# Transposing the normed rows by transfers, and search steps with output buffers of their own

### What does this kernel compute?

```python
# per core: s = 2048 rows, d = 1024
z = x @ w_in
(b_gate, c_gate, u, q, k, v, qi, ki, wi, gates) = split(z)
y_a = b_gate * causal_depthwise_conv(c_gate * u, conv_w)
ki = layer_norm(ki, idx_k_norm_g, idx_k_norm_b)
# score[t, s] = sum_h wi[t, h] * relu(qi[t, h] . ki[s]), causal; the 256 best s of each t are kept
y_b = dsa_sparse_attention(q, k, v, qi, ki, wi)
g = sigmoid(gates)
mix = (g_a * (y_a @ w_branch[0]) + g_b * (y_b @ w_branch[1])) @ w_o
h = layer_norm(ALPHA * x + mix, ln1_g, ln1_b)
ff = square(relu(h @ w_up)) @ w_down          # 1024 -> 4096 -> 1024
out = layer_norm(ALPHA * h + ff, ln2_g, ln2_b)
```

### What does the change do?

The transposing matmuls of unit "hT" and their evictions are gone; SyncE issues a transposing transfer from `nbt` to `hT` for each tile, with two semaphores in turn. The search steps write to two byte buffers, `spill`, and the wait for the mask transfer moves from the first search step to the mask's own instruction. `spill1` shares memory with `dturn`, so search steps and the turning of the denominators wait for each other on VectorE; `spill0` shares memory with one of the four gate buffers `sgr` of the merge, whose load now also waits for the last search step. The planner's tables are new, and the order of every engine with them.

```diff
--- before.py
+++ after.py
@@ -6,6 +6,7 @@
 
 F32 = mybir.dt.float32
 BF16 = mybir.dt.bfloat16
+BYTE = mybir.dt.uint8
 ALU = mybir.AluOpType
 AF = mybir.ActivationFunctionType
 AX = mybir.AxisListType
@@ -431,12 +432,10 @@
         _, i, it = u
         n = 128 * (i + 1)
         after = [("pool", ("bis", i, it - 1)), ("dve", ("range", i))]
-        if it == 0 and i >= 4:
-            after.append(("sp", ("mk", i - 2)))
         part("dve" if i % 2 else "act", 0.15 + n / 960 if i % 2 else 0.30 + n / 1200, after)
         part("pool", 1.2 if it < NIT - 1 else 1.7, [("dve" if i % 2 else "act", u)])
     elif kind == "mask":
-        part("dve", 0.3 + 0.6 * 0.128 * (u[1] + 1), [("pool", ("bis", u[1], NIT - 1))])
+        part("dve", 0.3 + 0.6 * 0.128 * (u[1] + 1), [("pool", ("bis", u[1], NIT - 1)), ("sp", ("mk", u[1] - 2) if u[1] > 3 else ("mk", -1))])
     elif kind == "mk":
         i = u[1]
         m = i // 4
@@ -505,7 +504,7 @@
         elif q == 2:
             after += all_on("dve", at_all("sc", [2]))
         elif q < 4:
-            after.append(("pe", ("ixb", 7, 3, 3)))
+            after += [("pe", ("ixb", 7, 3, 3)), ("act", ("bis", 14, NIT - 1))]
         part("sp", 0.55, after, lag=2.0, mb=0.28)
     elif kind == "pp":
         dc, m = u[1:]
@@ -527,10 +526,9 @@
         part("pool", 2.45, [("act", ("ln", u[1]))])
         part("sp", 0.55, [("pool", u)], lag=2.0, mb=0.5)
     elif kind == "nb":
-        part("act", 1.03, [("pool", ("lh", u[1])), ("pe", ("hT", u[1] - 2))] + all_on("pe", merge_all(["pp"], [0])))
+        part("act", 1.03, [("pool", ("lh", u[1])), ("sp", ("hT", u[1] - 2))] + all_on("pe", merge_all(["pp"], [0])))
     elif kind == "hT":
-        part("pe", 0.5, [("act", ("nb", u[1]))], take=[u])
-        part("any", evict_us(1024, 2), [("pe", u)], frees=[u])
+        part("sp", 0.6, [("act", ("nb", u[1]))], lag=3.0, mb=0.35)
     elif kind == "wup":
         n = u[1]
         part("sp", 0.55, all_on("pe", wup_after(n)) + all_on("pool", pre_all("w_up")), lag=2.0, mb=0.56)
@@ -544,7 +542,7 @@
         part("sp", 0.2, all_on("pool", [("lh", t) for t in range(NT)]), lag=2.0, mb=1.0)
     elif kind == "up":
         _, g, f = u
-        part("pe", 8 * mm(512), [("sp", ("wup", g * 8 + f // 4)), ("pe", ("down", g - 1, 2))] + [("any", ("hT", 4 * g + t)) for t in range(4)], take=[u])
+        part("pe", 8 * mm(512), [("sp", ("wup", g * 8 + f // 4)), ("pe", ("down", g - 1, 2))] + [("sp", ("hT", 4 * g + t)) for t in range(4)], take=[u])
         n = g * NF + f
         part("act", act_us(512), [("pe", u), ("dve", ("up", (n - 3) // NF, (n - 3) % NF))] + (all_on("pe", merge_all(["pp"])) if n < 3 else []), frees=[u])
         part("dve", 0.42, [("act", u)] + ([("pe", ("down", g - 1, t)) for t in range(4)] if g else all_on("pool", merge_all(["pp"]))))
@@ -570,10 +568,10 @@
 DMA_RATE = 0.18
 WITH_PAIR = {2: (("attention", (0,)), ("attention", (3,))), 3: (("projections", (2,)),), 4: (("attention", (2,)),), 5: (("projections", (3,)),)}
 AFTER_PAIRS = (("attention", (1,)), ("gates", ()), ("convolution", ()))
-LEAD = {'bis': -1336, ..., 'hT': 503, ..., 'mask': -437, ...}
+LEAD = {'bis': -213, ..., 'hT': 2334, ..., 'mask': 6984, ...}
 SAME_SHAPE = 0
 SWITCH_US = 0.12
-NUDGE = {('at', 0, 0): 6040, ..., ('wo', 3): -2}
+NUDGE = {('at', 0, 0): 6852, ..., ('wo', 3): 7}
 BANKS = {"sc": (0, 1, 2, 3), "ixl": (0, 1, 2, 3), "acc": (5, 6, 7), "sacc": (4, 5, 6)}
 URGENT = ("bis", "mask", "mk", "range", "ixe", "dn", "ym", "dw")
 EARLY = ("const", "xl", "x", "ki", "kn", "kit", "qi", "q", "k", "v", "ixa", "ixb", "sc", "pv", "cc", "cu", "cb", "mk")
@@ -788,6 +786,7 @@
     k.dw = [at((162 + i) * KB, "dw%d" % i, [8, 64], BF16) for i in range(2)]
     k.ptile = at(166 * KB, "ptile", [RING, 2, 512], BF16)
     k.dturn = at(182 * KB, "dturn", [512], F32)
+    k.spill = [at(o * KB, "spill%d" % e, [S], BYTE) for e, o in enumerate((164, 182))]
     k.rcb = at(184 * KB, "rcb", [512], F32)
     k.w_qi = [at((186 + 2 * j) * KB, "w_qi%d" % j, [NCH, 128], BF16) for j in range(4)]
     k.w_q = [at((194 + 2 * j) * KB, "w_q%d" % j, [NCH, 128], BF16) for j in range(4)]
@@ -845,6 +844,7 @@
     k.gs_out = [signal("gs_out%d" % i) for i in range(4)]
     k.gl_in = [signal("gl_in%d" % i) for i in range(4)]
     k.gw_in = [signal("gw_in%d" % i) for i in range(3)]
+    k.ht_in = [signal("ht_in%d" % i) for i in range(2)]
     k.xr_in = [signal("xr_in%d" % i) for i in range(3)]
     k.h_out = [signal("h_out%d" % i) for i in range(3)]
     k.hr_in = [signal("hr_in%d" % i) for i in range(3)]
@@ -1014,20 +1014,13 @@
                                          start=(c == 0), stop=(c == NCH - 1))
                 i.then_inc(*done.on(u + (half,)))
             done.name(u)
-        elif kind == "hT":
-            t = u[1]
-            b = bank(u)
-            pe.wait_ge(*act.at(("nb", t)))
-            for c in range(NCH):
-                i = nc.tensor.transpose(b.bf16[:, c * 128:(c + 1) * 128], k.nbt[t % 2][:, c * 128:(c + 1) * 128], k.ident)
-            i.then_inc(*done.on(u))
         elif kind == "up":
             _, g, f = u
             n = g * 8 + f // 4
             b = bank(u)
             pe.wait_ge(*k.wup_in[n % 4].at(("in", n)))
             for t in range(4 * g, 4 * g + 4):
-                pe.wait_ge(*by(("hT", t)).at(("hT", t)))
+                pe.wait_ge(*k.ht_in[t % 2].at(("in", t)))
             project(u, b.f32, lambda c: k.wup[n % 4][:, c, (f % 4) * 128:(f % 4 + 1) * 128], k.hT[g])
         elif kind == "down":
             _, g, t = u
@@ -1089,12 +1082,10 @@
             sm = k.sm[p % 2][0]
             if it == 0:
                 act.wait_ge(*dve.at(("tab", i_)))
-                if i_ > 3:
-                    act.wait_ge(*k.mk_in[0].at(("in", i_ - 2)))
             else:
                 act.wait_ge(*pool.at(("mid", i_, it - 1)))
             act.wait_ge(*done.now())
-            nc.scalar.activation(out=k.junk[0][:, 0:n], in_=k.score[2 * (p % 2)][:, 0:n], func=AF.Sign, bias=sm[:, 8:9], scale=1.0,
+            nc.scalar.activation(out=k.spill[0][:, 0:n], in_=k.score[2 * (p % 2)][:, 0:n], func=AF.Sign, bias=sm[:, 8:9], scale=1.0,
                                  accum_out=sm[:, 36 + it:37 + it]).then_inc(*done.on(("cnt", i_, it)))
         elif kind == "sc":
             _, m, hp, j = u
@@ -1138,14 +1129,9 @@
         elif kind == "nb":
             t = u[1]
             act.wait_ge(*pool.at(("lh", t)))
-            act.wait_ge(*pe.at(("hT", t - 2)))
+            act.wait_ge(*k.ht_in[t % 2].at(("in", t - 2)))
             act.wait_ge(*pe.all(merge_all(["pp"], [0])))
             nc.scalar.copy(out=k.nbt[t % 2], in_=k.nn[t % 3]).then_inc(*done.on(u))
-        elif kind == "hT":
-            t = u[1]
-            act.wait_ge(*pe.at(u))
-            nc.scalar.copy(out=k.hT[t // 4][:, :, (t % 4) * 128:(t % 4 + 1) * 128], in_=ps.of(u).bf16.rearrange("p (c t) -> p c t", c=NCH)).then_inc(*done.on(u))
-            ps.of(u).free(done, u)
         elif kind == "up":
             _, g, f = u
             n = g * NF + f
@@ -1185,6 +1171,7 @@
             v.wait_ge(*done.now())
             nc.vector.bn_stats(out=k.st[t % 2][:, half * 6:(half + 1) * 6], in_=r[:, half * 512:(half + 1) * 512]).then_inc(*done.on(("st" + name, t)))
 
+    turned, counted = ("rden", -1), ("cnt", -1)
     for u in units:
         kind = u[0]
         if kind == "const":
@@ -1303,18 +1290,21 @@
             sm = k.sm[p % 2][1]
             if it == 0:
                 v.wait_ge(*done.at(("tab", i_)))
-                if i_ > 3:
-                    v.wait_ge(*k.mk_in[1].at(("in", i_ - 2)))
             else:
                 v.wait_ge(*pool.at(("mid", i_, it - 1)))
                 v.wait_ge(*done.at(("cnt", i_, it - 1)))
-            nc.vector.tensor_scalar(out=k.junk[1][:, 0:n], in0=k.score[2 * (p % 2) + 1][:, 0:n], scalar1=sm[:, 8:9], scalar2=0.0,
+            v.wait_ge(*done.at(turned))
+            v.wait_ge(*done.at(counted))
+            counted = ("cnt", i_, it)
+            nc.vector.tensor_scalar(out=k.spill[1][:, 0:n], in0=k.score[2 * (p % 2) + 1][:, 0:n], scalar1=sm[:, 8:9], scalar2=0.0,
                                     op0=ALU.is_ge, op1=ALU.add, accum_out=sm[:, 36 + it:37 + it]).then_inc(*done.on(("cnt", i_, it)))
         elif kind == "mask":
             i_ = u[1]
             p, e = i_ // 2, i_ % 2
             n = 128 * (i_ + 1)
             v.wait_ge(*pool.at(("tau", i_)))
+            if i_ > 3:
+                v.wait_ge(*k.mk_in[e].at(("in", i_ - 2)))
             if e == 0:
                 v.wait_ge(*act.at(("cnt", i_, NIT - 1)))
             else:
@@ -1335,6 +1325,8 @@
             n = 4 * m + hp
             v.wait_ge(*pe.at(("pv", m, hp, 4 * m + 4 - GROUP)))
             v.wait_ge(*done.at(("ym", (n - 1) // 4, (n - 1) % 4)))
+            v.wait_ge(*done.at(counted))
+            turned = ("rden", m, hp)
             nc.vector.transpose(out=k.dturn, in_=ps.of(("acc", m, hp, 1)).f32).then_inc(*done.on(("turn", m, hp)))
```

(14 more changed lines are left out.)

### Where does the old version spend its time?

The page is one execution under the profiler, slowest core; times in us unless marked ns, Lnnn a source line. Parts: engine busy times, 40 slices in busy tenths (PEclk is TensorE's granted clock), DMA queues, the critical chain, the costliest instruction groups (busy, mean ns, idle before and its releaser), DMA issues.

```text
span 1092.5 us, 20492 instructions; the slowest of 8 cores (1083.4 to 1092.5 us)
## 1 busy us (share of the span) xinstructions
PE 1045.8 (96%) x6674; PEld 457.7 (42%) x6674; DVE 676.6 (62%) x1196; ACT 500.2 (46%) x693; POOL 338.2 (31%) x793
## 2 busy tenths in 40 slices
PE   7999999999989889999988999999999999999997
PEld 3445343433334333433333444444444444444443
DVE  1679859886878898889959666544224422442243
ACT  1768868886977864874503553402320132003200
POOL 6375555553421551014437443501001100110011
PEclk9999999999999999999999999999999999999998
DMA  9831466967565559984496855843432243214011
GB/s 140 140 68 26 77 142 157 184 134 164 132 160 91 88 97 159 153 253 159 146 316 195 298 201 174 285 139 116 154 117 78 74 176 136 78 62 170 1 59 39
DMA packets 51943, 151.28 MB, mean 138 GB/s; under 512 B 21664, under 2 KB 21920, under 8 KB 45728
## 3 DMA queue, kind: packets, MB, share of 16 engines
q1 hardware_dynamic: 44544, 114.70, 32.5%
q0 software_dynamic: 7296, 35.28, 21.0%
HBM read 147.32 MB, written 49.28 MB: 180 GB/s over the span
## 4 chain that ended last, share of the span: by engine, by line
PE 80%; issue 6%; DVE 4%; POOL 4%; DMA 3%; ACT 2%; DVEq 0%; POOLq 0%; ACTq 0%; SPq 0%
PE psum L877 41%; PE psum L1039 20%; PE psum L979 5%; PE psum L1013 5%; PE psum L962 3%; PE psum L932 3%; PE psum L950 2%; DMA w_qi<-w_qi 1%; DMA w_o<-w_o_b 1%; DVE ptile L1332 1%; POOL tk L1506 1%; ACT ptile L1105 1%; DMA maskT<-junk 1%; DVE cacc L1380 1%; PE psum L921 1%
## 5 line engine op out<-in xcount | busy, mean ns | idle before, releaser
L877 PE MATMUL psum<-mT,wup 128*128 128x512 bf16 x1024 | 223.8, 379 | 0.4 <-ACT rt L1156 0.4
L1039 PE MATMUL psum<-w_dn,upT 128*128 128x512 bf16 x1024 | 221.7, 379 | 0.0
L1156 ACT ACTIVATE rt<-psum 128x512 bf16<-128x512 f32 x128 | 76.3, 597 | 248.1 <-PE psum L877 243.1
L1105 ACT ACTIVATE ptile<-psum 128x1024 bf16<-128x1024 f32 (+3 forms) x160 | 136.3, 893 | 65.9 <-PE psum L962 65.4
L1039 PEld LDWEIGHTS psum<-w_dn,upT 128*128 128x128 bf16 x1024 | 100.2, 98 | 120.6
L877 PEld LDWEIGHTS psum<-mT,wup 128*128 128x128 bf16 x1024 | 99.8, 98 | 119.5 <-issue 0.6
L1422 DVE TENSOR_TENSOR upT<-rt 128x512 bf16<-128x512 bf16 x128 | 58.6, 462 | 136.3 <-ACT rt L1156 135.9
L1459 POOL TENSOR_SCALAR mv<-mv 128x1 f32<-128x1 f32 (+1 forms) x36 | 15.9, 443 | 382.6 <-DVE mv L1174 382.4
L877 PE MATMUL psum<-xT,w_gs 128*128 128x512 bf16 x512 | 123.2, 387 | 0.5 <-ACT sgs L1131 0.4
L1182 DVE SCALAR_TENSOR_TENSOR xr<-xr,psum 128x512 f32<-128x512 f32 x64 | 43.6, 681 | 124.2 <-PE psum L1039 115.0
L1311 DVE TENSOR_SCALAR_CACHE_REDUCE junk<-score,tk 128x512 bf16<-128x512 f32 (+6 forms) x70 | 107.8, 1540 | 19.0 <-POOL tk L1502 10.3
(11 more groups left out here) (112 smaller groups left out, 1263.2 us busy)
## 6 DMA issues: line engine op xcount, KB each, us to landing
wup<-w_up_b SPq DMA_DIRECT2D x32, 1024.0 KB, 5.0
g_scr<-sgs SPq DMA_DIRECT2D x32, 512.0 KB, 5.5
sgr<-g_scr SPq DMA_DIRECT2D x32, 512.0 KB, 4.6
w_up_b<-w_up POOLq DMA_DIRECT2D x16, 512.0 KB, 7.5
xr<-x SPq DMA_DIRECT2D x16, 512.0 KB, 5.7
h_scr<-nn SPq DMA_DIRECT2D x16, 512.0 KB, 5.6
xr<-h_scr SPq DMA_DIRECT2D x16, 512.0 KB, 3.3
out<-nn SPq DMA_DIRECT2D x32, 256.0 KB, 2.8
```

Of the source, the lines that this page charges most:

```text
L877: i = nc.tensor.matmul(p, w(c), x[:, c, :], start=(c == 0), stop=(c == n - 1))
L1039: i = nc.tensor.matmul(b.f32, k.upT[f][:, t * 128:(t + 1) * 128], k.w_dn[f // 4][:, f % 4, half * 512:(half + 1) * 512], start=(f == 0), s ...
L1105: nc.scalar.activation(out=k.ptile[:, a % RING, :, 0:n], in_=ps.both(u + (0,), n), func=AF.Exp, scale=0.125).then_inc(*done.on(("exp", m, ...
L1156: nc.scalar.activation(out=k.rt[n % 3], in_=ps.of(u).f32, func=AF.Relu).then_inc(*done.on(u))
```

### How fast was the old version?

| | |
|---|---|
| time, median of 3 (lowest to highest) | 1103.86 us (1099.26 to 1291.08) |
| the profiled execution's own time | 1093.78 us |
| its span on the slowest core | 1092.5 us (cores: 1083.4 to 1092.5) |
| mean granted TensorE clock of that core | 0.988 |
| busy: TensorE, VectorE, ScalarE, GpSimd | 1045.8 (96%), 676.6 (62%), 500.2 (46%), 338.2 us (31%) |
| chain of waits: share of TensorE | 80% |

### What was predicted before the run?

The prediction took TensorE to bound the kernel, busy 526.9 of the first 560 us. It summed 1103.9 - 7.2 + 1 - 1 - 2 = about 1095 us, range 1081 to 1110.

### Did it help?

New time over old: 1.027, so slower.

The changed kernel took 1139.36 us, median of 4 executions (1128.58 to 1288.28), against 1101.56 us, median of 4, for the kernel before. The ratio is 1.027, 95% interval 1.019 to 1.034: slower, though whether by more than 2% is not settled. In a second measurement beside the kernel before it was 1.016, interval 1.009 to 1.024. The ratios leave out executions in which one die's cores ran at a lower granted clock; the medians do not.

The account below looks back on a forecast made before the run.

Parts of the forecast that it names:

- The search's own buffers free its first step ... I credit 1 us: Search steps on ScalarE and VectorE: no wait for the mask transfer two tiles before, 3.5 us in total; 1 us gained.
- 16 x 0.45 = 7.2 us: TensorE's 128 transposing matmuls removed: 16 groups of 8 in the chain of waits, 0.45 us each, 7.2 us gained.
- I charge 1 us: Normed rows' transposing transfers: a group's first up projection some 2.5 us later if uncovered, but other work ready; 1 us lost.
- The stock of ready work that the prediction saw: Where normed rows are transposed: output and earlier up projections stand ready, TensorE idling only about 1 us in 100.
- I count 2 us gained: Replanned order, all stages: TensorE idles 33 us in the first 560 us; estimated 2 us gained, some us either way.
- The strongest way to slower: New transposes meet busy DMA queues, TensorE lacks work: four groups at some 12 us, about 1145 us; over 2% slower: 0.09.

### Why was the prediction wrong?

The forecast was 1095 us, a little faster; it was 2.7% slower at first and 1.6% in a repeat. The main cause is a jam of the DMA engines near 375 us. Two loads of w_p, issued by GpSimd in 8192-byte packets, met the transposing transfers of the last two masks in 256-byte packets. With those loads, and GpSimd's issues behind them, held until the masks had landed, and nothing else changed, the same kernel took 1098.24 us, ratio 1.001, and the longest mask landing fell from 92.7 to at most 11.4 us.

- **"The search's own buffers free its first step ... I credit 1 us": the step that failed.** Taking away the search's wait for a mask transfer was priced by the 3.5 us that engines stood in it. What it did besides was to let a new order of units start other transfers together, and nothing in the prediction asked which. Before (core 5), the first search steps of tiles 14 and 15 came at 350.8 and 352.8 us, masks 14 and 15 at 396.1 and 409.8 us, as each search ended, and w_p behind both. In the changed kernel (core 7) the search of tile 14 began at 300.4 us and both had ended by 346 us. Masks 14 and 15 now stood behind the transfers of masks 12 and 13, which left only at 367.6 and 369.1 us, as SyncE waited for an earlier block's attention; so they were written 2.5 us apart, and the w_p loads follow the second by 1.8 us. The wait's removal did this only together with the new order. With the buffers and moved waits alone, in the old order, the searches began no earlier (0.6 us later on core 7), the two masks stayed 14 us apart, and the ratio was 1.007 (1.002 to 1.012): nothing of the 1 us came. The 2 us counted for the new order, without a row behind it, did not come either.
- **How the jam reaches the end of the kernel.** Not through the masks. In the kernel before with mask 14's transfer held back, landings of 24.8 to 39.5 us cost nothing that could be measured (ratio 1.002, 0.999 to 1.005), and with w_p held as well the two landed in 3.7 to 4.0 us. It reaches the end through TensorE's instructions: no instruction packet started between 377.2 and 432.1 us on the slowest core, and TensorE stood for 36.7 us, till 1.4 us after one that started at 436.5 us had landed. In two profiles of the changed kernel nine such stretches all began at one of two places in TensorE's program, 258 recorded instructions apart, and seven ended 1.4 to 2.3 us after an instruction packet had landed. All eight cores whose longest mask landing was 46 us or more had such a stretch, of 4.5 to 36.7 us, and none of the eight below had. Three of these lost 6.9 to 10.0 us in TensorE through the moved wait itself: VectorE stood at mask 15 for mask 13's transfer, which spread the two masks 10.2 to 13.2 us apart, and their longest landing was 12.6 to 15.8 us. The Trainium skill, "DMA: Bandwidth & Descriptors", section "Queues, rings and completion order", says that each DMA engine takes the queues in turn and changes only between packets. The trace agrees that queues hold one another up, but turns alone don't explain w_p packets of up to 21.0 us, where half of them took 0.62 us or less.
- **"16 x 0.45 = 7.2 us" off TensorE, for the transposing matmuls: right in size.** On core 0, at about the same clock in both profiles (0.993 and 0.990), TensorE's busy time went from 1043.87 to 1036.87 us.
- **"I charge 1 us" for the transfers' landing: right only in the new order.** With the transfers alone in the old order TensorE stood 7.7 to 9.7 us at one of them, which landed after 11.0 to 13.0 us, and the kernel took 1102.58 us, ratio 1.004 (1.000 to 1.008). The stock of ready work that the prediction saw was not at that place. "Advanced Engine Details and Errata" of the Trainium skill, section "X-Bar Transpose (TRN2)", calls transposing transfers as fast as plain ones; here a transposing transfer of 256 KB landed in a median of 6.9 us, and a plain load of 512 KB (`xr`) in the same profile in 6.2 us, so for its bytes the transposing one was the slower.
- **"I count 2 us gained" from the new order: not seen.** The kernel with w_p held shows the change without its jam, and it gained nothing. Means over eight cores, in us, from the gaps between TensorE's records (matmuls and weight loads) and from the granted clock below full (the time of its stretches that start after 20 us, by the missing share):

```text
                       mean span  idle, all  100-200  300-400  400-500  600-700   lost to clock
before                    1087.7       33.4      2.8      9.1      3.8      0.9             9.5
changed, w_p held         1087.7       37.8      9.8      6.8      0.3      2.6            13.5
changed (1st profile)     1096.6       44.3      9.7      7.2      6.4      2.8            18.4
```

Of the 7.2 us saved, 4.4 went to more idle time, most of it (7.0 us, against gains elsewhere) between 100 and 200 us, and 4.0 to the lower clock: 7.2 - 4.4 - 4.0 = -1.2 us, measured 0.0. No run had the new order alone, so what of this is the order's and what the transfers' is not shown. How a hole costs clock beside its own length is seen in the one of 36.7 us (402.1 to 438.9 us): the granted clock fell from 2.4 to 1.2 GHz at 405.5 us and stayed there until 443.1 us, 4.2 us past the hole's end.

- **The strongest way to slower** (1145 us) had the mechanism half right: transposing transfers meeting busy queues. It placed it at the new transfers of the normed rows, and it was at the old ones of the masks, whose size nobody had changed.

What stays open: why on the same core and code the longest landing is 92.7 us in one profile and 15.8 us in the other (core 7), or 21.9 and 62.1 us (core 6), and whether it is w_p's packet size or the state of the queues on its arrival that matters. Loads of w_cv (6144-byte packets) in the same burst only slowed the transfers. No run varied the packet size. Which part of the new order makes the idle time at 100 to 200 us wasn't tried either.

### What carries over to other kernels?

Before taking a wait away, list the transfers whose start it sets, and look for what will now be in flight together; price it by that, not by the time engines stand in it. Before adding one to a queue, list what stands behind it: one new wait on SyncE moved two mask transfers by 48 us where the order was kept. Keep transposing transfers, with their thousands of small packets, apart from large loads that GpSimd issues, by a wait on their landing. And in a program on eight cores read every core: a stall that half of them never see is paid in full.

### What did the runs show of the hardware?

- A transposing transfer and a load from GpSimd's queue can nearly stop each other: 256-byte packets went from a mean of 23 to 37 ns to one of 504 ns, and 8192-byte ones up to 21.0 us, with the DMA engines counted as busy at 1.44 and moving 43 GB/s.
- A jam of the data queues starves an engine of its instructions. The profile gives such time as "issue", with no releaser; the instruction packets among the DMA records (none for 55 us) show what it is, and so does the place: nine stretches on eight cores began at only two points of TensorE's program.
- SyncE's issue of a transposing transfer, 1.5 us undisturbed, took up to 55.2 us in the jam (54.4 us in the first profile), and held back whatever stood behind it in that queue.
